# One more buffer for fetched weight items, in the memory of the gating rows, and a later place for the last one

## The edit

The list of rooms gets a new one, `mixing`, in the memory of `sum_rows` and `wsT`. It is free once all 16 heads' scores are done and may hold items up to the last of `out0`. The room `hidden0` (memory of the first FFN's hidden values) is entered in the plan five items later. The plan follows: item 29 (`in0`, number 13) goes to `mixing` where it had buffer 1, which item 12 had held; each later item waits for the use that the item before it waited for, up to item 60; item 45 is the second and last in `mixing`. Of the items that follow, 61 to 63 wait for the uses of items 46 to 48 (before: 46, 47, and for 63 the end of the first FFN, in `hidden0`), 64 to 67 for those of 49 to 52 (before: 48 to 51), and item 68 takes `hidden0` (before: it waited for item 52). From item 69 on each waits for the same use as before.

```diff
 ROOM = {"high2": (6, N_ITEMS), "high3": (FIRST["k"] - 1, N_ITEMS), "own": (FIRST["k"] - 1, N_ITEMS),
         "queries": (9.5, N_ITEMS), "inputs0": (FIRST["ao"] - 1, 23), "inputs1": (FIRST["ao"] - 1, 31),
-        "hidden0": (FIRST["sv"] - 1, N_ITEMS)}
+        "mixing": (FIRST["ao"] - 0.5, FIRST["sv"] - 1), "hidden0": (FIRST["sv"] + 4, N_ITEMS)}
...
         room_at["queries"] = top[0]
         top[0] += 4 * ITEM
+        room_at["mixing"] = top[0]
         sum_rows = place("sum_rows", [G + 1, G * OWN])
...
                     sp.wait_ge(items_used, FIRST["ao"])
+                elif SLOT[n] == "mixing":
+
+                    sp.wait_ge(s_done, H)
                 elif SLOT[n] == "hidden0":
 
                     sp.wait_ge(x1_done, 4)
```

## The program it belongs to

```python
# layer 0: forgetting attention, 16 heads of 64
q, k, v, f_logit = split(rms_norm(x) @ w_in)             # 1024 x (3*1024 + 16)
c = cumsum(log_sigmoid(f_logit + b_f))
s = q @ k.T * scale + c[t] - c[s]                        # causal
x = x + (softmax(s) @ v) @ w_out                         # 1024 x 1024
x = x + (silu(g) * u) @ ffn_w_out[0]                     # g, u = rms_norm(x) @ ffn_w_in[0], hidden 2816
# layer 1: chunked spatial gating, chunks of 128 tokens, 16 groups of 128
u, v = split(gelu(rms_norm(x) @ sgu_w_in))               # 1024 x 4096
mixed = einsum('gts,bcsgd->bctgd', tril(w_s), layer_norm(v)) + b_s
x = x + (u * mixed) @ sgu_w_out                          # 2048 x 1024
x = x + (silu(g) * u) @ ffn_w_out[1]                     # as above, with the second layer's weights
return rms_norm(x)
```

## The kernel as it stood

| | |
|---|---|
| time, median of 3 runs | 419.82 us (418.23 to 437.79) |
| the profiled execution: time / span of its slowest core | 421.17 us / 418.9 us |
| spans of the eight cores | 413.9 to 418.9 us |
| TensorE busy | 397.5 us, 95% of the span |
| VectorE / ScalarE / GpSimd busy | 223.9 / 214.9 / 43.6 us |
| moved by DMA | 116.31 MB, mean 278 GB/s |
| chain that ended last, by engine | PE 75%, DMA 10%, DVE 8%, ACT 4% |
| an item of `su`, issue to landing, median of 7 | 13.9 us |

### One profiled run, no edit

The page is one execution under the profiler, slowest core; times in us unless marked ns, Lnnn a source line. Parts: engine busy times, 40 slices in busy tenths (PEclk is TensorE's granted clock), DMA queues, the critical chain, the costliest instruction groups (busy, mean ns, idle before and its releaser), DMA issues.

```text
span 418.9 us, 4868 instructions; the slowest of 8 cores (413.9 to 418.9 us)
## 1 busy us (share of the span) xinstructions
PE 397.5 (95%) x1894; PEld 276.4 (66%) x1894; DVE 223.9 (53%) x268; ACT 214.9 (51%) x276; POOL 43.6 (10%) x42
## 2 busy tenths in 40 slices
PE   8999999999999899999999999989999899997674
PEld 8878878788888776788888887764543444442222
DVE  2896568763564537899888888794100300000004
ACT  5846257676554746987787777843120412112002
POOL 2431000321111100000000000155050000000000
PEclk9999999999999969999999999999999999999997
DMA  7999999952220959999899999999999999999960
GB/s 194 329 324 331 329 311 321 335 171 102 100 102 0 300 165 289 273 327 314 275 300 334 338 334 332 335 310 347 333 338 334 341 336 325 342 325 334 341 216 25
DMA packets 19801, 116.31 MB, mean 278 GB/s; under 512 B 2610, under 2 KB 3011, under 8 KB 6724
## 3 DMA queue, kind: packets, MB, share of 16 engines
q1 hardware_dynamic: 19040, 114.89, 83.7%
q10 hardware_dynamic: 740, 1.12, 1.0%
HBM read 115.75 MB, written 0.26 MB: 277 GB/s over the span
## 4 chain that ended last, share of the span: by engine, by line
PE 75%; DMA 10%; DVE 8%; ACT 4%; issue 2%; SPq 1%; ACTq 0%; DVEq 0%
PE bank L1171 15%; PE bank L1173 14%; PE bank L1172 14%; PE bank L1478 11%; DMA raw<-w_out 8%; PE bank L1489 5%; PE bank L1499 3%; PE bank L1310 3%; DMA x_in<-x_all 2%; PE bank L1371 2%; DVE wl L819 1%; ACT wh L556 1%; PE bank L1303 1%; DVE wl L831 1%; DVE wl_queries L831 1%
## 5 line engine op out<-in xcount | busy, mean ns | idle before, releaser
L831 DVE TENSOR_TENSOR wl<-raw,wh 128x2048 fp32r<-128x2048 f32 x24 | 54.7, 2287 | 7.6 <-ACT wh L556 7.3
L556 ACT ACTIVATE wh<-raw 128x2048 fp32r<-128x2048 f32 x24 | 45.8, 1915 | 8.1 <-PE bank L1173 5.5
L1478 PE MATMUL bank<-raw,h_own 128*64 128x512 f32 x192 | 45.1, 601 | 1.2 <-DVE h_own L857 1.2
L831 DVE TENSOR_TENSOR wl<-raw,high 128x2048 fp32r<-128x2048 f32 x15 | 34.2, 2287 | 3.9 <-ACT high L556 3.9
L1110 DVE TENSOR_TENSOR xT<-xT,bank 128x256 f32<-128x256 f32 x4 | 1.7, 420 | 56.5 <-PE bank L1555 56.5
L556 ACT ACTIVATE high<-raw 128x2048 fp32r<-128x2048 f32 x15 | 28.7, 1918 | 4.4 <-PE bank L1173 4.4
L1171 PE MATMUL bank<-wl,hT 128*128 128x512 f32 x68 | 27.7, 407 | 0.6 <-DVE wl L831 0.5
L1124 DVE TENSOR_TENSOR aT<-bank,sg 128x128 f32<-128x128 f32 x11 | 3.2, 291 | 46.8 <-ACT sg L793 46.8
L1478 PEld LDWEIGHTS bank<-raw,h_own 128*64 128x64 f32 x192 | 12.4, 136 | 21.7 <-issue 19.5
L1171 PE MATMUL bank<-xl,wh 128*128 128x512 f32 x64 | 26.4, 412 | 0.0
L1173 PE MATMUL bank<-wh,hT 128*128 128x512 f32 x64 | 25.3, 396 | 0.0
(11 more groups left out here) (256 smaller groups left out, 851.1 us busy)
## 6 DMA issues: line engine op xcount, KB each, us to landing
raw<-w_in SPq DMA_DIRECT2D x30, 1024.0 KB, 20.2
raw<-w_out SPq DMA_DIRECT2D x15, 1024.0 KB, 9.4
raw<-w_su SPq DMA_DIRECT2D x7, 1024.0 KB, 13.9
raw_high<-w_in SPq DMA_DIRECT2D x6, 1024.0 KB, 11.1
raw<-w_q SPq DMA_DIRECT2D x4, 1024.0 KB, 24.0
raw<-w_k SPq DMA_DIRECT2D x4, 1024.0 KB, 27.3
raw<-w_ao SPq DMA_DIRECT2D x4, 1024.0 KB, 15.7
raw<-w_sv SPq DMA_DIRECT2D x4, 1024.0 KB, 11.6
```

The costliest lines, as they stand in the source:

```text
L556: nc.scalar.activation(hi_of(n), raw_of(n), ACT.Copy).then_inc(w_hi, 1)
L831: nc.vector.tensor_tensor(lo_of(n), raw_of(n), hi_of(n).bitcast(F32), ALU.subtract).then_inc(w_lo, 1)
L1478: ins = nc.tensor.matmul(bank[b][side(kk % 2), :], h_own[:, kk, :], piece(raw_of(n), k), start=kk < 2, stop=kk >= KD - 2)
```

## Forecast, written ahead of the run

The stream of fetched items was taken to set the kernel's end. One item's fetch gained at the end of attention gave 419.8 - 3.1 = 416.7 us, in a range of 414.3 to 419.6 us.

## Measured

Run time went down by 0.74%.

| | before | after |
|---|---|---|
| time, median of 20 runs | 420.52 us | 417.5 us |
| ratio, with its 95% interval | | 0.9926 (0.9905 to 0.9946) |
| span of the profiled slowest core | 418.9 us | 415.3 us (core 4) |
| span, median of cores 0 to 3 / 4 to 7 | 414.5 / 415.6 us | 414.5 / 414.2 us |
| moved by DMA | 116.31 MB, mean 278 GB/s | 116.31 MB, mean 280 GB/s |

In the second series of experiments, and in many executions of the last one, two or more cores had a lower granted clock than the rest, so there the text compares the mean span of the cores whose clock was 0.98 or more, not the times.

A forecast was written before the change was run, and what follows sets the result against it.

The forecast's parts named there:

- the stream of fetched items sets the end: Kernel end: the wait chain ends in the last item's 33.10 us transfer, DMA share 1.00 and 0.99 from 330 us.
- one more room moves the next fetch at the end of attention from 154.44 us to about 142.8 us: End of attention: one more buffer, free after the last scores, lets the item issued at 154.44 us go at about 142.8 us.
- the hole of some 5 us shrinks to about 2 us, and the stream runs 3.1 us ahead: End of attention: a 1,048,576-byte item, 3.1 us at 335 GB/s, fills part of the DMA idleness; gain 3.1 us.
- an idle microsecond counts only if it is not paid back by another gap: Before 330 us: DMA idleness costs time at the end only if no other gap pays it back; no size given.
- Issue times afterwards are the same, with the next item in each: After the end of attention: SyncE issues at the same times, each one item further on; stream 3.1 us ahead.
- the lead survives the last room's being handed out five items later: Second mixer: from the 61st item issue times are as before, four items some 2.8 us later; the landings keep the lead.
- a dry queue near 260 to 275 us: Second mixer: fewer fetches ahead lose 6.2 us against 3.1 us gained, giving 422.9 us; no separate chance given.

The follow-up runs named there:

- the second series of experiments: On another chip, against the kernel before (412.1 us mean span): whole change 408.9, new room alone 408.8, new room held back 408.7, one room less 412.6 us.
- the last one: On a third chip, the whole change altered so the new room holds item 29 only and `hidden0` is handed out as before: ratio 1.0007 to the kernel before.

## Looking back

### Why the size was right and the reason half wrong

**The main cause.** The change makes SyncE issue every item from the end of attention to the gating mixer one use earlier, where a use is TensorE's last read of an item, which frees its buffer. Before and after the change the queue of fetches runs dry for the last time near 200 to 216 us, in the first FFN (DMA shares from 200 to 210 us of 0.86 to 0.95 before and 0.81 to 0.96 after), and from there it stays full to the end. What counts is that the items issued from then on, up to the gating mixer, go one use earlier: the stream of items is ahead by one item, 1,048,576 bytes at 335 GB/s or 3.1 us. The time fell by 3.0 us, 420.5 to 417.5 us. A kernel that used the new room for one item only, so that the hole in the transfers at the end of attention was filled but all issues from 204 to 208 us on (the cores differ) came as before, gained nothing (ratio 1.0007, interval 0.9986 to 1.0027). A kernel that kept the new room shut until that hole was over gained as much as the change: 3.4 us, against 3.2 us for the whole change beside it (mean spans of the cores at full clock 408.7 and 408.9 us, against 412.1 us before, with standard errors of 0.4 to 0.5 us on the differences). In that kernel the queue was dry at the hole (shares of 0.06 to 0.70 from 150 to 158 us) and full behind it (0.99 to 1.00 from 158 to 200 us), so the hole itself was its last dry moment.

**That the stream of fetched items sets the end: right.** Before and after, the chain of waits ends in a transfer that took 33.10 and 33.53 us from issue to landing, behind a full queue, and the DMA engines are busy at a share of 0.99 to 1.00 from 330 us to its landing. It is the transfer of the last item fetched whole, and not that of the last item, as the prediction read it: two more items follow it in pieces. The sum does not use the difference.

**That one more room moves the next fetch at the end of attention from 154.44 us to about 142.8 us, behind the one before it: right.** After the change the two fetches were issued at 142.96 and 144.35 us (core 4). The DMA share from 150 to 158 us is then 0.97 to 1.02 on all cores, so nothing is left of the hole, where the prediction left some 2 us.

**That the gain comes from this hole, "the hole of some 5 us shrinks to about 2 us, and the stream runs 3.1 us ahead": this step failed.** First, the 5 us hole belonged to one core. On the other seven the DMA share from 150 to 158 us was 0.74 to 1.04, a loss of some 2 us at most. The prediction carried the slowest core's hole over to the kernel. On that core TensorE's granted clock fell to 0.50 from 148 to 152 us, where another core's stayed at 1.00, and its uses came 3 us later from there on: SyncE's issues were 3.0 us behind that core's at the hole (154.44 against 151.44 us) and still in the first FFN (195.12 against 192.10 us). Second, a lead won in the hole doesn't last: whatever was fetched ahead is forgotten when the queue next runs dry, and it does near 200 to 216 us, since the room of item 27 is not used again and SyncE there waits two uses, not one, for its next room. Filling the hole alone moved the idle time there: the DMA share from 200 to 210 us was 0.50 to 0.72 on the eight cores, against 0.86 to 0.95 before. The forecast of 3.1 us came out because one item's fetch is also what the true cause is worth; that the two have the same price is luck. The prediction named the right test, that an idle microsecond counts only if it is not paid back by another gap, and had no look at this gap.

**"Issue times afterwards are the same, with the next item in each": right, and the true cause.** The prediction used this sentence for the survival of a lead won in the hole; by itself it gives the 3.1 us, since at the last dry moment the item that is fetched is one further on, and behind it the transfers follow one another without a pause.

**That the lead survives the last room's being handed out five items later, because transfers are queued: right at the full clock.** With the new room and the last room handed out as before, the cores at full clock took 408.8 us, with the whole change 408.9 us. The danger that the prediction named, a dry queue near 260 to 275 us, did not come: after the change the DMA share was 0.99 to 1.02 from 260 to 270 us and 0.96 to 0.99 from 270 to 280 us on the eight cores, before 0.98 to 1.01 and 0.96 to 0.99.

**What the prediction left out: the clock.** On a chip whose cores were granted 0.81 over much of 180 to 270 us, rooms came free every 3.3 us, slower than an item is fetched. There the kernel with the new room, and the last room handed out as before, had DMA shares of 0.70 to 0.91 as late as 260 to 270 us, and its time was 0.9983 of that before (0.9956 to 1.0009). The reading, which no run separates from other effects of the lower clock, is that there the last dry moment lies behind the items that are issued one use earlier. The change itself was not run on that chip, so whether its later hand-out keeps more of the gain there is open.

### What to carry to other kernels

Where a fetch stream sets the end, find the last moment at which its queue runs dry: what is fetched ahead before it is worth nothing, and what counts is how many uses ahead each item is issued from then on. Read a hole on all cores before pricing it; one that stands in the slowest core's trace alone may be that execution's, and may be a sign of what made the core slow (here a granted clock of 0.50) and not the reason. Before judging an extra buffer, compare the time to use an item with the time to fetch it, at the clock that the chip grants: the order of the two can turn round (2.9 against 3.1 us at the full clock here, 3.3 against 3.1 us at 0.81).

### What was not expected of the hardware

The same kernel before ran at 420.5 us in the original runs and at 428.5 us on another chip, where the mean granted clock was 0.92 against 0.99. On a further chip pairs of cores, not whole groups of four, were often held lower: in one execution with the whole change cores 2 and 3 had a mean clock of 0.927 and 0.923 and took 428.2 and 427.5 us, while the other six stood at 0.980 to 0.993 and took 407.0 to 410.7 us. In that execution's trace core 2 was granted 0.81 from 60 to 180 us and 0.99 from 180 us on:

```profile
60.00:100.00 40.00, 40.00 (x174) 0.81 0.69 232
100.00:150.00 50.00, 50.00 (x249) 0.81 0.17 64
150.00:180.00 30.00, 29.52 (x129) 0.81 0.89 282
180.00:300.00 120.00, 117.92 (x517) 0.99 0.96 315
```

Cores at a mean clock of 0.91 to 0.935 took 427.7 us with the whole change (18 spans) and 430.2 us before (26), 2.5 us less. So the change gained there, though the mean clock was as low as on the chip where the new room gained nothing. That agrees with the reading that the clock counts from the last dry moment on: on the core shown it was low before 180 us and nearly full behind it.
